# Moving four tiny SBUF tensors behind the large ones in a 1-core fp32r transformer kernel

**Profiler page.** One profiled execution on the slowest core, in us unless ns is written; L12 is line 12 of the kernel. 1 busy time (PEld: TensorE's weight loads), 2 busy tenths in 40 slices (PEclk: granted clock), 3 DMA queues, 4 the chain that ended last, 5 costly groups with the idle time before them and its releaser, 6 DMA issues.

```text
span 1533.9 us, 18585 instructions
## 1 busy us (share of the span) xinstructions
PE 1489.1 (97%) x6951; PEld 1212.1 (79%) x6951; DVE 810.7 (53%) x802; ACT 676.3 (44%) x771; POOL 111.0 (7%) x95
## 2 busy tenths in 40 slices
PE   6999999999999999999999999999999988999998
PEld 5888878677888888888888788888877786688887
DVE  4555466546445565545534456445556754465454
ACT  4434455455443444444545444444456542254442
POOL 0000005140000000000000200000010710000000
PEclk9999999799999999999999999999999999799999
DMA  7655755115555655566654454655664101255551
GB/s 248 203 182 190 239 175 196 68 56 191 191 182 180 201 173 186 189 191 193 219 192 155 147 167 162 206 178 185 199 207 161 56 1 55 83 174 183 180 188 71
DMA packets 157301, 253.15 MB, mean 165 GB/s; under 512 B 9744, under 2 KB 101568, under 8 KB 156992
## 3 DMA queue, kind: packets, MB, share of 16 engines
q1 hardware_dynamic: 154416, 247.21, 49.0%
q10 hardware_dynamic: 2832, 5.20, 1.0%
HBM read 251.33 MB, written 1.05 MB: 165 GB/s over the span
## 4 chain that ended last, share of the span: by engine, by line
PE 92%; DVE 3%; ACT 3%; issue 1%; DMA 0%; ACTq 0%; POOL 0%; SPq 0%; DVEq 0%
PE bank L1617 27%; PE bank L1619 26%; PE bank L1618 26%; ACT w_hi L566 1%; DVE w_lo L1113 1%; PE bank L1679 1%; PE bank L1629 1%; PE bank L2115 1%; PE bank L1807 1%; PE bank L1805 0%; PE bank L2127 0%; DMA x<-in_x 0%; ACT hid L575 0%; PE bank L1717 0%; PE bank L2021 0%
## 5 line engine op out<-in xcount | busy, mean ns | idle before, releaser
L1113 DVE TENSOR_TENSOR w_lo<-raw,w_hi 128x2048 fp32r<-128x2048 f32 x227 | 519.3, 2292 | 363.3 <-ACT w_hi L566 362.9
L1617 PE MATMUL bank<-w_hi,xT_hi 128*128 128x512 f32 x1360 | 544.4, 400 | 10.3 <-DVE w_lo L1113 7.1
L566 ACT ACTIVATE w_hi<-raw 128x2048 fp32r<-128x2048 f32 x230 | 438.3, 1911 | 227.6 <-PE bank L1619 226.5
L1619 PE MATMUL bank<-w_hi,xT_lo 128*128 128x512 f32 x1360 | 532.5, 392 | 0.0
L1618 PE MATMUL bank<-w_lo,xT_hi 128*128 128x512 f32 x1360 | 532.0, 391 | 0.0
L1617 PEld LDWEIGHTS bank<-w_hi,xT_hi 128*128 128x128 f32 x1360 | 257.1, 189 | 64.6 <-DVE w_lo L1113 6.8
L1619 PEld LDWEIGHTS bank<-w_hi,xT_lo 128*128 128x128 f32 x1360 | 256.6, 189 | 54.9
L1618 PEld LDWEIGHTS bank<-w_lo,xT_hi 128*128 128x128 f32 x1360 | 257.2, 189 | 50.4 <-issue 0.7
L1617 PE MATMUL bank<-w_hi,hT_hi 128*128 128x512 f32 x480 | 190.8, 398 | 1.0 <-DVE hT_lo L1126 1.0
L1619 PE MATMUL bank<-w_hi,hT_lo 128*128 128x512 f32 x480 | 190.4, 397 | 0.0
L1618 PE MATMUL bank<-w_lo,hT_hi 128*128 128x512 f32 x480 | 190.1, 396 | 0.0
(11 more groups left out here) (281 smaller groups left out, 946.3 us busy)
## 6 DMA issues: line engine op xcount, KB each, us to landing
raw<-in_ffn_w_in SPq DMA_DIRECT2D x176, 512.0 KB, 4.7
raw<-in_ffn_w_out SPq DMA_DIRECT2D x88, 512.0 KB, 4.2
raw<-in_w_ff SPq DMA_DIRECT2D x64, 512.0 KB, 4.3
raw<-in_rt_w_in SPq DMA_DIRECT2D x48, 512.0 KB, 4.6
raw<-in_w_in SPq DMA_DIRECT2D x28, 512.0 KB, 4.7
raw<-in_da_w_in SPq DMA_DIRECT2D x24, 512.0 KB, 4.6
raw<-in_rt_w_out SPq DMA_DIRECT2D x16, 512.0 KB, 4.1
raw<-in_da_w_out SPq DMA_DIRECT2D x8, 512.0 KB, 4.5
```

The source lines that it names most:

```text
L566: act.activation(w_hi[:, n % RING, :], raw[:, n % RING, :], ACT.Copy).then_inc(hi_ready, 1)
L1113: dve.tensor_tensor(w_lo[:, n % RING, :], raw[:, n % RING, :], w_hi[:, n % RING, :].bitcast(F32), ALU.subtract).then_inc(lo_ready, 1)
L1617: pe.matmul(dst, lT_hi, r_hi, start=start, stop=False)
L1619: return pe.matmul(dst, lT_lo, r_hi, start=False, stop=stop)
```

**Old kernel.**

| what | before |
|---|---|
| time, median of 3 runs | 1540.48 us (1534.75 to 1544.46) |
| span of the profiled execution | 1533.9 us |
| PE busy | 1489.1 us, 97% of the span |
| PE weight loads busy | 1212.1 us, 79% |
| DVE busy | 810.7 us, 53% |
| ACT busy | 676.3 us, 44% |
| POOL busy | 111.0 us, 7% |
| HBM traffic | 165 GB/s over the span |
| granted TensorE clock, mean | 0.983 of full speed |

**Reference program.**

```python
def _swiglu(xn, w_in, w_out):
    a, b = jnp.split(xn @ w_in, 2, axis=-1)
    return (jax.nn.silu(a) * b) @ w_out
...
for i in range(DEPTH):                      # DEPTH = 2
    h = x + 0.5 * _swiglu(_rms(x, ffn1_norm[i]), ffn1_w_in[i], ffn1_w_out[i])
    xn = _rms(h, mix_norm[i])
    m = _diff_attention(xn, ...) if kind == 0 else _retention(xn, ...)
    h = h + m.astype(h.dtype)
    x = h + 0.5 * _swiglu(_rms(h, ffn2_norm[i]), ffn2_w_in[i], ffn2_w_out[i])
...
mixed = jnp.concatenate([o_att, o_dn], axis=-1) @ w_out[layer]
h = h + mixed
z = rms_norm(h, ffn_norm_gain[layer]) @ w_ff1[layer]
h = h + jnp.square(jax.nn.relu(z)) @ w_ff2[layer]
```

**Change tried.** Each `sb` call takes the next free bytes of every partition. `sumsq`, `meansq`, `rstd` and `neghalf` hold 2 + 2 + 2 + 64 floats, 280 bytes of a partition. They stood between `gains` and `relu`; now they stand behind `bias`. So `raw`, `w_hi`, `w_lo`, `x`, `xg`, `xT_hi`, `xT_lo` and `gains` keep their addresses; `relu`, `hid`, `hT_hi`, `hT_lo`, `table`, `room`, `qT`, `kT` and `bias`, whose sizes are multiples of 512 bytes, move down and begin at multiples of 512 bytes, as the first eight do. Nothing else is edited.

```diff
@@ -89,10 +89,6 @@
         xT_hi = sb("xT_hi", [P, KD, T], F32R)
         xT_lo = sb("xT_lo", [P, KD, T], F32R)
         gains = sb("gains", [P, 2, D])
-        sumsq = sb("sumsq", [P, 2])
-        meansq = sb("meansq", [P, 2])
-        rstd = sb("rstd", [P, 2])
-        neghalf = sb("neghalf", [P, 64])
         relu = sb("relu", [P, 2, 512])
         silu_a = relu[:, :, 0:256]
         hid = sb("hid", [P, 2, 512])
@@ -109,6 +105,10 @@
         kT = sb("kT", [P, 8, T])
         bias = sb("bias", [P, 8, T])
 
+        sumsq = sb("sumsq", [P, 2])
+        meansq = sb("meansq", [P, 2])
+        rstd = sb("rstd", [P, 2])
+        neghalf = sb("neghalf", [P, 64])
         da_gain = sb("da_gain", [P, 2])
         lam_exp = sb("lam_exp", [P, 4])
         lam = sb("lam", [P, 1])
```

**Forecast.** The prediction took TensorE to bound the kernel; 1540 us less 0 to 2 us for the hT matmuls, with 0.1 us mostly hidden on other engines, gave 1539 us, range 1530 to 1549 us.

**After the run.** Change in run time: -0.72%.

| | before | after |
|---|---|---|
| time, median | 1540.48 us (1534.75 to 1544.46) | 1525.87 us (1524.61 to 1532.65) |
| span of the profiled execution | 1533.9 us | 1523.6 us |
| PE busy | 1489.1 us | 1479.5 us |
| granted TensorE clock, mean | 0.983 | 0.983 |

The ratio is 0.9928, with a 95% interval of 0.9904 to 0.9952: about 11 us, or 0.7%, faster. The two medians lie 14.6 us apart, which that interval still holds; the two profiled executions, both at a mean clock of 0.983, lie 10.3 us apart. The predicted time was 1539 us, and its range ended at 1530 us.

The account below looks back on a forecast made before the run.

Parts of the forecast that it names:

- What bounds the kernel: Whole kernel: TensorE bounds it, holding 92% of the chain that ended last, with DVE and ACT 3% each.
- the price of the operand's place: 1440 feed-forward second-product matmuls with displaced hT: 396 against 391 ns, at most 7 us, of which 0 to 2 us gained.
- the stage: Feed-forward's second product against its first: short waits and the clock there were to explain most of the 5 ns gap.
- ScalarE and VectorE: Copies into hT_hi and xT_hi both 599 ns, subtractions into hT_lo and xT_lo 691 and 688 ns: 0.1 us, mostly hidden.
- The way to the other side: Two engines meet on one memory part, 1440 hT matmuls grow 12 ns each, 1557 us; slower by over 1%: chance 0.04.

**Why the prediction was wrong.**

The change made the kernel 0.7% faster by the ratio of the runs (medians 1525.87 us against 1540.48 us), where 1539 us was predicted with a range from 1530 to 1549 us. The main cause: TensorE starts its fp32r matmuls with 512 moving columns every 227 ns on average if the stationary and the moving operand lie a multiple of 256 bytes apart within a partition, and every 232 to 234 ns at the other distances that the runs had. Before the change the hidden values hT, the stationary operand of 1440 matmuls, lay 96 bytes (modulo 256) off the weights; after it they lie at a multiple. Those matmuls went from 234.1 to 226.9 ns a step, and 1440 x 7.2 ns = 10.4 us accounts for the whole 10.3 us that the span of the profiled execution lost.

**What bounds the kernel: right.** The prediction said that TensorE bounds the kernel, with 92% of the chain that ended last. So 7 ns saved on each of these matmuls went into the time in full.

**The step that failed: the price of the operand's place.** The prediction compared the matmuls with hT and those with xT, 396 and 391 ns, saw that their difference would be worth 7 us if the address caused it, and then put most of it down to the stage, "but the moving weights and not the stationary operand set a matmul's length". It booked 0 to 2 us; the runs show about 10 us. That reason rested on no row, and the runs contradict it. The row that could have tested it was at hand: the matmul starts in the kernel before stand 227 ns apart with xT and 234 ns with hT, in stretches without a wait and at the full granted clock, so neither waits nor the clock could be the cause. Two runs refute it directly. With hT put 32 bytes off, the steps with hT went back to 233.1 ns and the time to 1537.7 us, while xT, in its old place, kept 227.5 ns. With xT put 32 bytes off, the steps of the other 4080 matmuls rose to 233.2 ns and the time to 1553.55 us; hT, which came to lie 128 bytes further from the weights by that, rose to 232.2 ns.

**The size within that step was too small as well.** 5 ns from the mean rows stood for 7.2 ns. The xT mean is raised by about 2 ns that have nothing to do with addresses: after the change, with both at a mean step of about 227 ns, the xT matmul of the same line still reads 391 ns and the hT matmul 389 ns. A mean over 1360 instances mixes stretches; the distance of consecutive starts in a quiet stretch does not.

**ScalarE and VectorE: right.** ScalarE's copy into hT_hi took 599 ns and VectorE's subtraction into hT_lo 691 ns, before and after, at either address.

**The way to the other side did not come about.** The prediction's way to a slower kernel was that the new addresses bring two engines onto the same part of the memory and each hT matmul grows by 12 ns. They shrank by 7 ns instead, and no other group of instructions moved by more than 1.0 us.

**Why "aligned" is not the reason.** The prediction asked whether a buffer off a 512-byte multiple costs anything, and the first theory after the result was that an operand must lie on some such fixed grid. Neither survives. With hT moved by 64 bytes its matmuls stayed slow (233.4 ns); moved by 128 against the weights, still slow (232.2 ns); with weights, xT and hT all shifted by 128 bytes, and hT by 256 more, all were fast (227.6 and 226.9 ns, 1527.88 us); with the weights alone moved by 32 bytes and both stationary operands left at their old places modulo 512, all 5520 were slow (233.2 ns, 1556.15 us). So neither operand has a good address of its own; their distance counts. The buffers of the changed kernel do not begin at multiples of 512 by the allocator's addresses but 128 past them, and it is fast because all share that remainder.

What the hardware does in those 5 to 7 ns is not shown. In the trace of the kernel before, 5384 of the 5520 loads of these stationary operands start within 0.01 us of the start of a matmul, the one ahead of their own, as in these two lines of its timeline (start us, duration us). By these records the two operands are read side by side:

```profile
126.14 0.40 PE L1617 MATMUL bank<-w_hi,hT_hi 128*128 128x512 f32 x1
126.14 0.19 PEld L1618 LDWEIGHTS bank<-w_lo,hT_hi 128*128 128x128 f32 x1
```

That they hinder each other where their addresses run out of step fits the dependence on the distance, but the load's own record is 188 ns long in both kernels, so the trace doesn't show where the time goes, and slow steps also follow a break in the stream at distance 0 (last section). The Trainium skill, "TensorE: Matmul & The Clock Gate", section "Step-by-step: what each phase is for", says that the next weights load during the current matmul through a read port of its own: "Loading the next tile's weights doesn't steal SBUF read bandwidth from the running matmul." The overlap agrees with this trace. If nothing were lost by it, one would expect the same step at every distance; measured, it is 227 ns at multiples of 256 bytes and 5 to 7 ns longer elsewhere. The measurement decides on the step; that the loss lies in the two reads is argued, not shown.

**What to carry to other kernels.**

Where a stream of matmuls like these (fp32r, 128 x 128 stationary, 512 moving columns) bounds the kernel, lay out its stationary and moving buffers so that they differ by a multiple of 256 bytes in a partition: put the small tensors behind the large ones, and look at the allocator's addresses, not at the declared sizes. On 5520 such matmuls a wrong distance cost 30 to 40 us here, about 2% of the time: 1556.15 us with the weights alone put 32 bytes off, 1565.39 us with everything behind them moved by 128 bytes as well, against 1525.87 us. Before a gap of a few ns between two groups of the same instruction is put down to the stage, look at the distance of consecutive starts in a quiet stretch and multiply by the count.

**What the runs showed of the hardware.**

- The step of an fp32r matmul with 128 x 128 stationary and 512 moving columns depends on the distance of its two operands: 226.9 to 227.6 ns at 0 and 256 bytes, 232.2 to 234.3 ns at 32, 64, 96, 128 and 224 bytes (modulo 256). At other distances, with other types and shapes nothing was tried.
- The distance decides what a stream settles into, and not every single step. After a break (a step of 245 ns or more, or matmuls of another kind) the first steps, up to ten, can be slow at distance 0 too. So it is in the changed kernel after the transposes (start us, duration us), where the steps are 231, 236, 228, 232 and 231 ns and then 227 ns:

```profile
130.30 0.39 PE L1618 MATMUL bank<-w_lo,xT_hi 128*128 128x512 f32 x1
130.53 0.40 PE L1619 MATMUL bank<-w_hi,xT_lo 128*128 128x512 f32 x1
130.77 0.39 PE L1617 MATMUL bank<-w_hi,xT_hi 128*128 128x512 f32 x1
131.00 0.40 PE L1618 MATMUL bank<-w_lo,xT_hi 128*128 128x512 f32 x1
131.23 0.39 PE L1619 MATMUL bank<-w_hi,xT_lo 128*128 128x512 f32 x1
131.46 0.39 PE L1617 MATMUL bank<-w_hi,xT_hi 128*128 128x512 f32 x1
131.69 0.39 PE L1618 MATMUL bank<-w_lo,xT_hi 128*128 128x512 f32 x1
```

- From the eleventh step without a break on, every step of the changed kernel (2767 with xT, 1309 with hT) is 226 or 227 ns. In the kernel before, each of the 1309 with hT, 96 bytes off, is 230 to 238 ns: that stream never settles. The six other kernels show the same: 226 or 227 ns at a multiple of 256 bytes, 228 to 241 ns elsewhere.
- The slow steps are regular, not random: with hT 96 bytes off, stretches of the kernel before go through 231, 234, 235, 234, 231, 238, 237 ns again and again.
- The load's record stays at 188 ns before and after and gives no sign of any of this; only the starts and the matmul rows do.
